# Conditioning products of a two-layer hybrid backbone, moved from latent attention into the delta-rule scan

### Which function is being tuned?

```python
silu_c  = jax.nn.silu(c)         # (1, 1024)
silu_cc = jax.nn.silu(c_ctx)     # (1024,)
...
sh1, sc1, g1, sh2, sc2, g2 = jnp.split((silu_c @ ada_w[layer] + ada_b[layer])[:, None, :], 6, axis=-1)
csh1, csc1, cg1, csh2, csc2, cg2 = jnp.split((silu_cc @ ada_w[layer] + ada_b[layer])[None, None, :], 6, axis=-1)
y, yc = token_mixers(x * (1 + sc1) + sh1, xc * (1 + csc1) + csh1, ...)
x = layer_norm(DEEPNORM_ALPHA * x + g1 * (y @ w_out[layer]), ln1_g[layer], ln1_b[layer])
x = layer_norm(DEEPNORM_ALPHA * x + g2 * squared_relu_mlp(x * (1 + sc2) + sh2, ...), ln2_g[layer], ln2_b[layer])
```

### Which lines change?

Four of each layer's calls (vectors 2 to 5) run in the scan's steps 1 to 8, half a call per step; latent attention keeps two calls in the first layer and none in the second. Each chunk is loaded into a part of the token buffer that is free during the scan, in eight pieces of 256 KB, each issued when the one before has landed, the first of a chunk when the products of the chunk before are done. The reload of the tokens waits for the scan's last call. The products that nobody read remain in the last step only.

```diff
-ADA_WITH = [[(0, 2), (0, 3), (0, 4), (0, 5), (1, 0), (1, 1)], [(1, 2), (1, 3), (1, 4), (1, 5)]]
+ADA_WITH = [[(1, 0), (1, 1)], []]
+ADA_SCAN = (2, 3, 4, 5)
+ADA_RING = 4 + 2 * sum(len(calls) for calls in ADA_WITH)
...
+        scan_chunk = Xn[:, 0:KT * CW].rearrange("p (k n) -> p k n", k=KT)
+        scan_kept = Xn[:, KT * CW:KT * CW + 2 * CW].rearrange("p (a n) -> p a n", a=2)
...
+        def rows_before(L, j):
+
+            return ADA_RING + 2 * len(ADA_SCAN) * L + j
...
+            def on_step(what, s_):
+                return [(what, s_, 0, s_ - 1)] if 1 <= s_ <= 2 * len(ADA_SCAN) else []
+
+            def conds(s_):
+                return [("cond", s_, 0, c) for c in range(len(ADA_SCAN)) if s_ == 2 * c + 2]
...
-                plan += u(1) + late("off", 0) + late("off", 1) + soon("pk", 0)
+                plan += u(1) + on_step("keep", s_) + late("off", 0) + late("off", 1) + soon("pk", 0)
...
-                plan += u(4) + soon("pk", 1) + one("reach", s_, 1) + soon("atm", 1)
+                plan += [u(4)[0]] + on_step("turn", s_) + [u(4)[1]] + conds(s_) + soon("pk", 1) + one("reach", s_, 1) + soon("atm", 1)
...
-                plan += [("b", s_, 0, 0)] + soon("seed", 0) + soon("start", 1) + soon("mask", 1) + soon("seed", 1)
+                plan += [("b", s_, 0, 0)] + on_step("rows", s_ + 1) + soon("seed", 0) + soon("start", 1) + soon("mask", 1) + soon("seed", 1)
...
                 load(mine[PREP_HALVES])
+                for j in range(2 * len(ADA_SCAN)):
+                    if j:
+                        sp.wait_ge(sems["ada_rows"], rows_before(L, j))
+                    for k in range(KT):
+                        piece = KT * (rows_before(L, j) - ADA_RING) + k
+                        if k:
+                            sp.wait_ge(sems["ada_in"], 16 * piece)
+                        sp.dma_start(scan_chunk[:, k, :], d["ada"][rows_before(L, j)].rearrange("p (k n) -> p k n", k=KT)[:, k, :]).then_inc(sems["ada_in"], 16)
+                sp.wait_ge(sems["ada_mm"], rows_before(L + 1, 0) // 2)
...
-                    if what == "seed" and s_ and q == 0:
+                    if what == "rows":
+                        pe.wait_ge(sems["ada_in"], 16 * KT * (rows_before(L, lv + 1) - ADA_RING))
+                        for k in range(KT):
+                            g = 32 * (k % 4)
+                            for bank, at_col, c0, c1 in ((0, P, 0, CW - P), (1, P, CW - P, CW)):
+                                m = pe.matmul(ps[g:g + 32, bank, at_col:at_col + c1 - c0], silu_c[:, 2 * k:2 * k + 32], scan_chunk[:, k, c0:c1],
+                                              start=(k < 4), stop=(k >= 4), skip_group_check=True)
+                        m.then_inc(sems["ada_rows"], 1)
+                    if what == "turn":
+                        pe.wait_ge(sems["ada_kept"], rows_before(L, lv + 1))
+                        pe.wait_ge(sems["u_ysb1"], nth("u_ysb1", 4 * s_ + 4))
+                        for j in range(4):
+                            at_col = 2 * P + 2 * (4 * (lv % 2) + j)
+                            m = pe.matmul(ps[:, 3, at_col:at_col + 2], scan_kept[:, lv % 2, j * P:(j + 1) * P], cst["pick"],
+                                          start=True, stop=True, skip_group_check=True)
+                        if lv % 2:
+                            m.then_inc(sems["ada_mm"], 1)
+                    if what == "seed" and s_ == NT - 1 and q == 0:
                         pe.matmul(ps[:, 0, P:512], ident, rope_row[:, 0:512 - P], start=(q == 0), stop=True, skip_group_check=True)
...
                     if what == "b":
                         pe.wait_ge(sems["u_inv0"], nth("u_inv0", 2 * s_ + 1))
+                        if s_:
+                            pe.wait_ge(sems["ada_sum"], rows_before(L, min(2 * len(ADA_SCAN), s_ - s_ % 2)) // 2)
...
+                    if what == "keep":
+                        act.wait_ge(sems["ada_rows"], rows_before(L, lv + 1))
+                        A(scan_kept[:, lv % 2, 0:CW - P], ps[:, 0, P:CW], ACT.Copy)
+                        A(scan_kept[:, lv % 2, CW - P:CW], ps[:, 1, P:2 * P], ACT.Copy).then_inc(sems["ada_kept"], 1)
...
+                    if what == "cond":
+                        ada(L, ADA_SCAN[lv], 3, 2 * P)
```

More of the change, by code:

```diff
@@ L226 @@
     "phase", "chain_pe", "chain_act", "chain_dve", "chain_pool",
-    "chunk_in_0", "chunk_in_1", "last_in", "half_in_0", "half_in_1", "up_used", "down_used", "split", "h_high", "h_split", "hidden", "consts_in", "early_in", "params_in", "weights_in", "qk_parts", "out_done",
+    "chunk_in_0", "chunk_in_1", "last_in", "half_in_0", "half_in_1", "up_used", "down_used", "split", "h_high", "h_split", "hidden", "consts_in", "early_in", "ada_in", "weights_in", "qk_parts", "out_done",
     "w_high", "w_split", "half_free", "x_free", "x_back", "x_part_0", "x_part_1", "x_part_2", "x_part_3", "ln_out", "o_split", "silu_ready", "ada_rows", "ada_kept", "ada_mm", "ada_sum", "h_lat",
@@ L609, in latent_users @@
             return {of: (5 + i % 2, users[i - 2] if i >= 2 else None) for i, of in enumerate(users)}
+        scan_chunk = Xn[:, 0:KT * CW].rearrange("p (k n) -> p k n", k=KT)
+        scan_kept = Xn[:, KT * CW:KT * CW + 2 * CW].rearrange("p (a n) -> p a n", a=2)
+        assert KT * CW + 2 * CW <= KT // 2 * NTOK
+        def rows_before(L, j):
+            return ADA_RING + 2 * len(ADA_SCAN) * L + j
         def rows_ahead(L):
@@ L2190, in layer_end @@
                     return
-                act.dma_start(params[:], d["params"][L + 1]).then_inc(sems["params_in"], 16)
+                act.dma_start(params[:], d["params"][L + 1]).then_inc(sems["consts_in"], 16)
                 small_weights(L + 1)
@@ L2200, in layer_end @@
                 affine(1)
-                act.wait_ge(sems["params_in"], 16)
+                act.wait_ge(sems["consts_in"], 80)
                 mla_item(0)
@@ L2259, in flat, with ada @@
                 return ap.rearrange("p a b -> p (a b)")
-            def ada(L, v, bank=7):
+            def ada(L, v, bank=7, at_col=0):
                 if state["ada"] == 0:
@@ L2270, in ada @@
                 out = mods[:, L, 8 * v:8 * v + 8, :]
-                m = STT(out, ps[:, bank, 0:16].rearrange("p (a b) -> p a b", b=2), 0.5, spread(ada_b[:, L, 8 * v:8 * v + 8], 2, 2),
+                m = STT(out, ps[:, bank, at_col:at_col + 16].rearrange("p (a b) -> p a b", b=2), 0.5, spread(ada_b[:, L, 8 * v:8 * v + 8], 2, 2),
                         ALU.mult, ALU.add)
@@ L3228, in pack_weights @@
             ada += call(*which)
+    for L in range(DEPTH):
+        for v in ADA_SCAN:
+            ada += call(L, v)
+    for L in range(DEPTH):
         halves += [pack_half(w["w_in"][L], cols) for cols in (
```

### What did one profiled run look like?

One profiled execution on the slowest core, in us unless ns is written; L12 is line 12 of the kernel. 1 busy time (PEld: TensorE's weight loads), 2 busy tenths in 40 slices (PEclk: granted clock), 3 DMA queues, 4 the chain that ended last, 5 costly groups with the idle time before them and its releaser, 6 DMA issues.

```text
span 3872.0 us, 79743 instructions
## 1 busy us (share of the span) xinstructions
PE 3632.9 (94%) x34326; PEld 3040.6 (79%) x34326; DVE 1907.7 (49%) x3404; ACT 1102.5 (28%) x2541; POOL 1172.2 (30%) x997
## 2 busy tenths in 40 slices
PE   6999999889899999999997999999898999999997
PEld 4778888777788888888885778888677778888886
DVE  4455556555555333333347365556455554444446
ACT  3454234344322111111114454242344231111112
POOL 1431100145304333333322331200354143434432
PEclk8999999889899999999998999999899999999999
DMA  4240000100101010101011220000100111111111
GB/s 186 88 166 33 32 23 12 55 4 4 62 12 44 33 44 32 43 32 43 32 53 55 83 115 12 23 23 23 40 4 4 56 44 55 44 44 54 43 54 55
DMA packets 30696, 180.49 MB, mean 47 GB/s; under 512 B 2624, under 2 KB 8256, under 8 KB 15168
## 3 DMA queue, kind: packets, MB, share of 16 engines
q1 hardware_dynamic: 29104, 173.53, 12.1%
q10 hardware_dynamic: 1296, 2.61, 0.2%
HBM read 167.74 MB, written 8.39 MB: 45 GB/s over the span
## 4 chain that ended last, share of the span: by engine, by line
PE 82%; DVE 8%; ACT 4%; issue 2%; POOL 1%; DMA 1%; PEld 1%; ACTq 0%; PEldq 0%; DVEq 0%; POOLq 0%; SPq 0%
PE ps L1525 40%; PE ps L867 10%; PE ps L877 7%; PE ps L900 4%; PE ps L1003 3%; PE ps L1045 2%; PE ps L1336 2%; PE ps L1345 1%; PE ps L1310 1%; PE ps L909 1%; PE ps L1088 1%; PE ps L1373 1%; PE ps L1406 1%; PE ps L1110 1%; DVE Yn L2576 1%
## 5 line engine op out<-in xcount | busy, mean ns | idle before, releaser
L1525 PE MATMUL ps<-Yn_parts,ring_parts 128*128 128x512 f32 (+1 forms) x3888 | 801.2, 367 | 2.2 <-DVE Yn_parts L2843 1.9
L1525 PEld LDWEIGHTS ps<-Yn_parts,ring_parts 128*128 128x128 f32 x3888 | 672.2, 189 | 129.1 <-DVE Yn_parts L2843 5.2
L1525 PE MATMUL ps<-temp_parts,ring_parts 128*128 128x512 f32 (+1 forms) x2560 | 729.3, 371 | 5.3 <-DVE Hn_parts L2790 3.6
L3150 POOL TENSOR_TENSOR ring_parts<-ring,consts 128x2048 fp32r<-128x2048 f32 x62 | 286.4, 4619 | 1092.5 <-DMA ring<-in_ff 1092.5
L1525 PEld LDWEIGHTS ps<-temp_parts,ring_parts 128*128 128x128 f32 x2560 | 462.3, 188 | 93.2 <-issue 5.3
L2736 DVE SCALAR_TENSOR_TENSOR Xn<-ps,mods,Xn 128x256 f32<-128x256 f32 (+1 forms) x364 | 251.6, 691 | 559.4 <-PE ps L1525 501.8
L867 PE MATMUL ps<-ring_parts,Xn_parts 128*128 128x256 f32 x2560 | 505.5, 293 | 15.3 <-DVE Hn_parts L2320 12.1
L1525 PE MATMUL ps<-Hn_parts,ring_parts 128*128 128x512 f32 (+1 forms) x1280 | 469.7, 367 | 0.0
L2123 ACT ACTIVATE Yn<-ps 128x256 f32<-128x256 f32 (+1 forms) x160 | 88.5, 553 | 1240.1 <-PE ps L1525 1240.1
L867 PEld LDWEIGHTS ps<-ring_parts,Xn_parts 128*128 128x128 f32 x2560 | 418.3, 196 | 17.0 <-issue 12.3
L2842 DVE TENSOR_TENSOR Yn<-Yn 128x256 f32<-128x256 f32 (+1 forms) x160 | 179.5, 1122 | 404.7 <-ACT Yn_parts L2125 404.7
(11 more groups left out here) (356 smaller groups left out, 5469.3 us busy)
## 6 DMA issues: line engine op xcount, KB each, us to landing
ring<-in_ff SPq DMA_DIRECT2D x64, 1024.0 KB, 4.7
ring<-in_ada SPq DMA_DIRECT2D x22, 2048.0 KB, 8.7
ring<-in_halves SPq DMA_DIRECT2D x26, 1024.0 KB, 4.8
Xn<-in_x SPq DMA_DIRECT2D x2, 2560.0 KB, 11.0
Hn<-in_ada SPq DMA_DIRECT2D x2, 2048.0 KB, 20.7
Xn<-in_x SPq DMA_DIRECT2D x2, 2048.0 KB, 19.3
kept_x<-Xn SPq DMA_DIRECT2D x4, 1024.0 KB, 4.4
Xn<-kept_x SPq DMA_DIRECT2D x2, 2048.0 KB, 9.1
```

Source lines behind the costliest of these rows:

```text
L1525: m = pe.matmul(ps[:, bank, 0:hi - lo], w[a][:, k, j * P:(j + 1) * P], x[b][:, k, lo:hi], start=(k == 0 and part == 0), stop=(k == k_n - 1 ...
L3150: link(TT(by(half_hi[s]), by(half[s]), spread(ones, 1, HALF // P), ALU.mult))
```

### What were the times without the change?

| what | value |
|---|---|
| time, median of 3 | 3865.11 us |
| profiled execution, its own time | 3873.81 us |
| its span in the trace | 3872.0 us |
| TensorE matmul, busy | 3632.9 us (94%) |
| VectorE / ScalarE / GpSimd, busy | 1907.7 / 1102.5 / 1172.2 us |
| chain of waits: TensorE matmul | 82% |
| line 909 (weight chunks) in that chain | 1% |
| latent attention, first and second layer (150 to 343, 2199 to 2357 us) | TensorE busy 185.05 of 193 us, 154.03 of 158 us |
| scan, first and second layer (770 to 1034, 2774 to 3038 us) | TensorE busy 233.76 of 264 us, 231.22 of 264 us |
| DMA busy in the scan | 2% |

### Faster or slower?

Run time went up by 1.4%.

The change makes the kernel slower: 3921.68 us (median of four runs, 3909.80 to 3932.86) against 3867.86 us before, a ratio of 1.0137 with a 95% interval of 1.0115 to 1.0159. The profiled execution took 3914.67 us, with a span of 3912.9 us.

The account below looks back on a forecast made before the run. The prediction took TensorE to bound the kernel in both touched stages; 50 us gained in latent attention less 34 us added in the scan gave net 16 us saved, 3849 us, range 3822 to 3892 us.

Parts of the forecast that it names:

- The step that failed: Scan loads: eight serial 256 KB pieces take 9 to 25 us, about 18 us, and must fit a step of about 24.6 us.
- The gain in latent attention: Latent attention: each call costs 5.5 to 7.1 us of the path; eight leaving save 44 to 57 us, say 50 us.
- The price of the products in the scan: Scan: chunk products replacing fillers, turning products and ScalarE copies add about 2.1 us in each of 16 steps, 34 us.
- one of 0.59 us a step: Scan: the filler product comes ahead of a 0.59 us wait for ScalarE, which hides part of the added chunk products.
- The net without the loads: Whole kernel: net 16 us saved, giving 3849 us; faster by over 0.2% had chance 0.60.
- The way to slower that was named: Scan: 3.1 us pieces with 0.2 us waits stall TensorE 4 us in 14 steps, 56 us, about 3905 us; slower 0.23.

### Why was the prediction wrong?

**What decided it.** The loads of the weights in the scan made the kernel slower: with every product of the change in place but each layer's chunk loaded only once, it took 3850.7 us, a ratio of 0.9951 to the kernel before, and with the loads 1.0137. The difference, 72 us, is far more than the 43.6 us that the move gained in latent attention.

**The step that failed** was the sentence that eight serial pieces, estimated at about 18 us, fit into a step of about 24.6 us, and that loads which fit cost nothing: the sum that gave 3849 us had no term for them. Both halves were wrong. A 256 KB piece landed in 2.9 us, not in the 2.2 us or so that 18 us for eight imply, so eight pieces and the products that use them were a loop of 27.5 us, longer than a step, and TensorE waited 28.6 us for them over both scans. And loads that nothing waits for cost as well. With the eight serial pieces of 256 KB running but the products reading a table instead, the ratio was still 1.0041, 0.9% (35 us) above the kernel without loads; with four pieces of 512 KB, whose loop does fit, it was 1.0068.

**How a load costs without a wait.** With the loads TensorE stood longer without anything to issue, and its clock was lower; both were at their worst with one 2 MB load per chunk. The rows below are variants of the change: each layer's chunk loaded once and used for all products; the eight serial pieces with products that read a table, so that nothing waits; four serial pieces of 512 KB; the eight pieces issued at once; and one load of 2 MB per chunk. All is summed over both scans of one profiled execution each, with idle as the length less TensorE's busy time; that of the four serial pieces took 3906.9 us, 12.6 us more than its kernel's median.

| kernel | length | TensorE busy | idle | granted clock |
|---|---|---|---|---|
| before | 454.2 us | 406.7 us | 47.5 us | 0.91, 0.96 |
| chunk loaded once per layer | 466.2 | 436.9 | 29.3 | 0.90, 0.96 |
| eight serial pieces, no wait | 516.9 | 479.0 | 37.9 | 0.84, 0.83 |
| four serial pieces | 524.7 | 487.5 | 37.2 | 0.80, 0.84 |
| eight pieces at once | 548.3 | 504.4 | 43.9 | 0.77, 0.78 |
| one 2 MB load | 583.5 | 528.5 | 55.0 | 0.74, 0.73 |
| the change | 531.3 | 471.2 | 60.1 | 0.90, 0.81 |

In the five rows from the chunk loaded once to the 2 MB load the products are nearly the same in number, and TensorE waits for no load: idle time grows by 25.7 us, busy time by 91.6 us. Most of the price is thus not the gap but the clock after it: with one 2 MB load TensorE stood still for 2.9 us in one place and then ran 29 us at the lower of its two levels. In the change 31 of the 65 us that the loads add to the scans are idle time, of the size of the 28.6 us of waits for the data, and the other 34 us are busy time, nearly all of it in the second scan, at 0.81 in place of 0.96. Why the clock fell there and not in the first scan, which had most of the waits, stays open. The Trainium skill, on the page "TensorE: Matmul & The Clock Gate", section "HAM oscillation — how this bites in real kernels", tells of waits for a transfer after which a tile starts at the low clock each time. The trace agrees that the clock falls behind a gap, with 0.50 for 29 us behind one of 2.9 us, but this gap was no wait for a transfer's data.

Why TensorE has nothing to issue in such a gap can be read from the packet times in the traces. The queues of the first scan, before and after, and of the 2.9 us gap with the 2 MB load (packets, MB, share of 16 engines):

```profile
q8 instruction: 56, 0.92, 1.7%
...
q8 instruction: 58, 0.95, 1.5%
...
q8 instruction: 1, 0.02, 2.1%
```

The instruction queue moves packets of 16 KB, one about every 4 us. In the scans of the eight kernels traced (before, the change and six variants of it) there are 195 gaps of over 0.5 us that end on no semaphore, and every one of them ends 1.2 to 1.6 us after such a packet has landed. So TensorE stood there for instructions that came late. The kernel before has such gaps too, up to 1.8 us long, with no load in its scans; with the 2 MB loads they became up to 3.7 us. The Trainium skill, on the page "Runtime: NRT & Kernel Launch", section "Instruction fetch mechanics", says that an engine's sequencer fetches its instructions by its own DMA queue in blocks of 16 KiB, and calls that mostly hidden. In these scans it was not hidden. How the weights hold an instruction packet up is argued, not shown: the packet's own transfer took 1.0 us within a 2 MB load and outside one, so it is its start that came late, and no run here moved the one without the other.

**The gain in latent attention** was put at 50 us for eight calls. It was 43.6 us: 6.0 us a call in the first layer, 4.9 us in the second, where the estimate went from 5.5 to 7.1 us. The mechanism was right, the size somewhat high.

**The price of the products in the scan** was put at 34 us, 2.1 us a step. Without the loads it was 12.0 us, 0.75 us a step. TensorE's busy time did rise by 30 us, close to the forecast, but its idle time fell from 47.5 to 29.3 us: most of the added work filled time in which TensorE had stood. Of these 18 us, 11 are waits for ScalarE and VectorE (14.2 us before, 3.0 us there), of which the forecast had counted one of 0.59 us a step, and in part only; 7 are gaps without a semaphore.

**The net without the loads** came out at 3850.7 us against the 3849 us that were predicted. That is luck: the gain was 6 us too high and the price 22 us too high, and two stretches that had no term, between the first latent attention and the first scan and behind the second scan, became some 8 us longer, for a reason that stays open. On the chip of that run the kernel before took 3871.8 us, so 21 us were saved, where 16 were forecast.

**The way to slower that was named**, loads too long for a step, gave 3905 us and was the nearer picture. It put the whole price on the wait, 56 us; the traces show a wait of 28.6 us, half of that, and a lower clock behind gaps in the instructions for the rest.

### What carries over to other kernels?

A load moved under a stage with many small matmuls was not free here, though the DMA engines were idle in that stage: the scan's DMA share was 2%, and 16 MB a layer cost 72 us over both layers. With nothing waiting for them the loads still cost 35 us. Such a stage, with over 7000 matmuls in 231 us, also needs its instructions in time. Ask what each gap does to TensorE's clock before counting its length. The kernel with all the compute and no loads is the run that tells the price of the work from the price of the data.

### What was not expected of the hardware?

- A single 2 MB load per step was no better (3957 us; ratio 1.0179 to 1.0255) than the same bytes in eight pieces at once (3933 us; 1.0145 to 1.0204), and four serial pieces of 512 KB (3894 us; 1.0040 to 1.0097) were better than either.
- Loads of 2 KB, one at a time, followed one another every 1.3 us; 256 KB took 2.9 us and 512 KB 3.9 us.
- In the scans every gap of over 0.5 us with no semaphore behind it ended 1.2 to 1.6 us after a 16 KB packet of instructions had landed, in the kernel before, with no load there, as well.
- The same 32 records of conditioning products took 1.98 or 3.62 us from one step to another.
